# Attention block: V computed by token for all heads ahead of the pairs of heads, its context half inside the norm before it; only K and Q of the next pair between the steps of a pair

**Profile.** The page is one execution under the profiler, slowest core; times in us unless marked ns, Lnnn a source line. Parts: engine busy times, 40 slices in busy tenths (PEclk is TensorE's granted clock), DMA queues, the critical chain, the costliest instruction groups (busy, mean ns, idle before and its releaser), DMA issues.

```text
span 1719.5 us, 26045 instructions
## 1 busy us (share of the span) xinstructions
PE 1619.8 (94%) x9469; PEld 1302.4 (76%) x9469; DVE 730.9 (43%) x1392; ACT 737.7 (43%) x1117; POOL 806.3 (47%) x440
## 2 busy tenths in 40 slices
PE   4889999999999999999999899999987999999996
PEld 1775655769998988888887678888765788888885
DVE  2574795664447444344441544333432433332002
ACT  2532242546765455444322344444453544443221
POOL 1454334558788744444455332333325244444553
PEclk9899999999999999999999899999998899999998
DMA  8777777365565523232773212111203123333321
GB/s 320 247 211 209 214 220 212 123 196 170 173 189 157 148 95 98 88 96 83 290 266 111 60 33 79 44 43 43 79 25 98 60 90 95 98 98 91 100 79 49
DMA packets 70941, 222.62 MB, mean 129 GB/s; under 512 B 7888, under 2 KB 15568, under 8 KB 70608
## 3 DMA queue, kind: packets, MB, share of 16 engines
q1 hardware_dynamic: 68128, 213.62, 39.9%
q10 hardware_dynamic: 2736, 7.95, 1.3%
HBM read 216.03 MB, written 5.51 MB: 129 GB/s over the span
## 4 chain that ended last, share of the span: by engine, by line
PE 83%; DVE 6%; issue 4%; DMA 3%; ACT 2%; POOL 1%; DVEq 0%; ACTq 0%; POOLq 0%; SPq 0%
PE bank L1568 20%; PE bank L1569 20%; PE bank L1570 20%; PE bank L1802 3%; PE bank L1804 3%; PE bank L1803 3%; PE bank L1538 2%; PE bank L1880 2%; PE bank L1902 2%; PE bank L1890 1%; PE bank L1512 1%; DVE bank L1247 1%; DMA ada_raw<-in_mod_w 1%; DVE x_lat L1154 1%; PE bank L1583 1%
## 5 line engine op out<-in xcount | busy, mean ns | idle before, releaser
L616 POOL TENSOR_TENSOR w_lo<-w_raw,w_hi 128x1024 fp32r<-128x1024 f32 (+1 forms) x284 | 674.9, 2382 | 784.5 <-ACT w_hi L767 784.3
L767 ACT ACTIVATE w_hi<-w_raw 128x1024 fp32r<-128x1024 f32 (+1 forms) x284 | 294.3, 1037 | 197.9 <-PE bank L1570 186.9
L1568 PE MATMUL bank<-h_hi_lat,w_hi 128*128 128x512 f32 x864 | 340.2, 394 | 0.6 <-DVE u_lat L1271 0.6
L1569 PE MATMUL bank<-h_lo_lat,w_hi 128*128 128x512 f32 x864 | 339.2, 393 | 0.0
L1570 PE MATMUL bank<-h_hi_lat,w_lo 128*128 128x512 f32 x864 | 338.1, 391 | 0.0
L1568 PEld LDWEIGHTS bank<-h_hi_lat,w_hi 128*128 128x128 f32 x864 | 162.2, 188 | 50.3 <-issue 11.3
L1570 PEld LDWEIGHTS bank<-h_hi_lat,w_lo 128*128 128x128 f32 x864 | 162.3, 188 | 34.8
L1569 PEld LDWEIGHTS bank<-h_lo_lat,w_hi 128*128 128x128 f32 x864 | 162.3, 188 | 34.5
L1568 PE MATMUL bank<-h_hi_ctx,w_hi 128*128 128x256 f32 x560 | 163.6, 292 | 12.3 <-DVE h_lo_ctx L1178 8.1
L1569 PE MATMUL bank<-h_lo_ctx,w_hi 128*128 128x256 f32 x560 | 159.5, 285 | 0.0
L1570 PE MATMUL bank<-h_hi_ctx,w_lo 128*128 128x256 f32 x560 | 159.5, 285 | 0.0
(11 more groups left out here) (201 smaller groups left out, 2751.0 us busy)
## 6 DMA issues: line engine op xcount, KB each, us to landing
w_raw<-in_ffn_w_up SPq DMA_DIRECT2D x132, 512.0 KB, 3.6
ada_raw<-in_mod_w SPq DMA_DIRECT2D x52, 512.0 KB, 5.7
w_raw<-in_cv_w_pw SPq DMA_DIRECT2D x48, 512.0 KB, 5.4
w_raw<-in_ffn_w_down SPq DMA_DIRECT2D x48, 448.0 KB, 3.4
mod_rows<-in_mod_rows SPq DMA_DIRECT2D x32, 512.0 KB, 5.8
w_raw<-in_ffn_w_down SPq DMA_DIRECT2D x24, 512.0 KB, 3.6
w_raw<-in_na_w_qkv SPq DMA_DIRECT2D x24, 512.0 KB, 5.9
shifted_lat<-u_lat SPq DMA_DIRECT2D x32, 270.0 KB, 6.4
```

The lines of the kernel that those rows point to most:

```text
L616: pool.tensor_tensor(wlo[s][:, 0:kt * P], raw[s][:, 0:kt * P], whi[s][:, 0:kt * P].bitcast(F32), ALU.subtract).then_inc(w_lo, 1)
L767: act.activation(whi[s][:, 0:kt * P], raw[s][:, 0:kt * P], ACT.Copy).then_inc(w_hi, 1)
L1568: pe.matmul(b, whi[s][:, w], hi[:, a], start=(first and k == 0), stop=False)
L1569: pe.matmul(b, whi[s][:, w], lo[:, a], start=False, stop=False)
```

**Timings so far.**

| what | before |
|---|---|
| measured time, median of 3 runs (lowest, highest) | 1719.95 us (1717.3, 1726.01) |
| span of the profiled execution | 1719.5 us |
| TensorE matmul busy | 1619.8 us (94%), 9469 matmuls |
| VectorE busy | 730.9 us (43%) |
| ScalarE busy | 737.7 us (43%) |
| GpSimd busy | 806.3 us (47%) |
| chain that ended last, share on TensorE | 83% |
| granted TensorE clock | full in nearly all slices |

**Task.**

```python
def na_mixer(a_lat, a_ctx, w_qkv, w_o, rpb, with_ctx_queries):
    b, n, d = a_lat.shape
    rows = n // GRID_W                      # 8
    kh = min(NA_KH, rows)                   # 8
    qkv = (a_lat @ w_qkv).reshape(b, rows, GRID_W, 3, NA_HEADS, NA_HEAD_DIM)
    q_grid, k_grid, v_grid = qkv[..., 0, :, :], qkv[..., 1, :, :], qkv[..., 2, :, :]
    kv_c = (a_ctx @ w_qkv[:, d:]).reshape(b, a_ctx.shape[1], 2, NA_HEADS, NA_HEAD_DIM)
    k_c, v_c = kv_c[..., 0, :, :], kv_c[..., 1, :, :]
    ...
    def attend_row(r):
        ...
        s_loc = jnp.einsum('bnqhd,bknjhd->bhnqkj', q_row, k_slab,
                           preferred_element_type=jnp.float32) * scale + bias
        s_ctx = jnp.einsum('bnqhd,bchd->bhnqc', q_row, k_c,
                           preferred_element_type=jnp.float32) * scale
        s = jnp.concatenate([s_loc.reshape(b, NA_HEADS, NA_NCB, NA_KW, n_loc), s_ctx], axis=-1)
        p = jax.nn.softmax(s, axis=-1).astype(v_grid.dtype)
        p_loc = p[..., :n_loc].reshape(b, NA_HEADS, NA_NCB, NA_KW, kh, NA_KB_W)
        o = (jnp.einsum('bhnqkj,bknjhd->bnqhd', p_loc, v_slab)
             + jnp.einsum('bhnqc,bchd->bnqhd', p[..., n_loc:], v_c))
        return o.reshape(b, GRID_W, d)
    ...
# layer 1 in reference(): x has just left the FFN of layer 0
a_lat = modulate(rms_norm(x, mix_pre_g[i]), sh1, sc1)
a_ctx = modulate(rms_norm(h_ctx, mix_pre_g[i]), csh1, csc1)
y_lat, y_ctx = na_mixer(a_lat, a_ctx, na_w_qkv[j], na_w_o[j], na_rpb[j], not last)
x = x + g1 * rms_norm(y_lat, mix_post_g[i])
```

**Modification.**

- V of all heads is made in a phase of its own, by token: a chunk of 128 tokens of the activations is the stationary operand and half of V's features (512 columns of the weights) the moving one. The result needs neither windows nor turns. The weights of V are laid out for it on the host. The phase has three rounds of 4 weight blocks: context for half 1; context and latent for half 0; latent for half 1, for which the blocks of half 1 are loaded and split once more.
- The context products (16 parts of 6 matmuls) are set between the steps of the norm, 12 of them ahead of its second spread of the inverse root.
- For V by token the latent tokens are put in column order (8 rows of a column beside each other, beginning with the last 8 columns) by the scaling step of the norm. A chunk of 128 tokens is then 16 columns, and each block of queries sees two chunks. Bias and mask follow that order.
- K of the next pair is in places 0 to 4, Q in places 5 to 7; places 8 to 11 are empty, but for pairs 6 and 7, which hold parts of the output projection.
- On TensorE the pairs are written out one after the other, without a hardware loop.

```diff
...
-    phase("qkv", "qkv", LAT, KD // 2, [KD] * 6,
-          lambda it, j: w_block(na_w_qkv, it * (2 * P) + (2 - j % 3) * D + (j // 3) * P), ring=3)
+    phase("v", "v", LAT, len(V_HALVES), [KD] * 4,
+          lambda it, j: na_w_v[ds((V_HALVES[it] * 4 + j) * P, P), 0:KD * P])
+    phase("kq", "kq", LAT, KD // 2, [KD] * 4,
+          lambda it, j: w_block(na_w_qk, it * (2 * P) + (1 - j % 2) * D + (j // 2) * P))
...
-            kT = [sb(f"k{i}", L + C, on=g) for i in range(2)]
-            vT = [sb(f"v{i}", NB * NA_KH * KB_W + C, on=g) for i in range(2)]
-            vtok = [sb(f"v_by_token{i}", (2 * NB + 2) * P, on=g) for i in range(2)]
+            vtok = sb("v_by_token", (NB + 2) * D, on=g)
...
-        V_BANK, CTX_BANK, K_BANK, Q_BANK = bank[0], bank[1], bank[2], bank[0]
-        Q_FIRST = bank[3]
+        CTX_BANK, K_BANK, Q_BANK = bank[1], bank[2], bank[0]
+        V_CTX = {0: [bank[0], bank[1]], 1: [bank[2], bank[3]]}
+        V_LAT = {1: [bank[5], bank[7], bank[0], bank[1]], 2: [bank[2], bank[3], bank[4], bank[6]]}
         SCORES = [bank[5], bank[6]]
...
             def head_bias(m, hp):
                 if hp == 0:
                     pool.wait_ge(tab_in, m * 32 + 32)
                 for n in range(NB):
 
                     run = table[:, hp * RUN:(hp + 1) * RUN]
-                    rel = bass.AP(tensor=run.tensor, offset=run.offset + RUN - 1 - NA_KW - OFFS[n],
-                                  ap=[list(run.ap[0]), [-RPB_COLS, NA_KH], [-1, KB_W]])
+                    rel = bass.AP(tensor=run.tensor, offset=run.offset + RUN - 1 - NA_KW + EDGE,
...
+                    mk = bass.AP(tensor=mk.tensor, offset=mk.offset,
+                                 ap=[list(mk.ap[0]), [1, KB_W], [0, NA_KH]])
                     ins = pool.tensor_tensor(
-                        bias[hp][:, n * 512:n * 512 + 256].rearrange("p (k j) -> p k j", j=KB_W),
+                        bias[hp][:, n * 512:n * 512 + 256].rearrange("p (j k) -> p j k", k=NA_KH),
                         rel, mk, ALU.add)
                 ins.then_inc(bias_rdy, 1)
...
+            ph = phases["v"]
+            lo_first(ph, phases["down0l"])
+            for j in range(ph.per):
+                lo_ahead(ph, 0, j, False)
             pool.wait_ge(blk, ph.blk0)
...
             pool.wait_ge(bias_z, 2)
             pool.wait_ge(mask_in_s, 16)
-            lo_first(ph, phases["down0l"])
             head_bias(0, 0)
             head_bias(0, 1)
...
+            def v_ctx_out(it, c):
+
+                if it == 0:
+                    act.wait_ge(blk, ph.blk0 + ph.per)
+                else:
+                    act.wait_ge(v_pe, c + 1)
+                act.activation(v_rows(NB + c, V_HALVES[it]), V_CTX[it][c][:, :], ACT.Copy).then_inc(v_ctx_ev, 1)
...
-            ph = phases["qkv"]
-            hi_first(ph, phases["down0l"])
-
-            def v_out(q):
-
-                for n in range(NB):
-                    ins = act.activation(vT[q][:, n * WIN:(n + 1) * WIN].rearrange("p (r c) -> p r c", c=KB_W),
-                                         window(V_BANK[:, 0:L], n, 0, NA_KH), ACT.Copy)
-                ins.then_inc(kv_ev, 1)
-                act.activation(vT[q][:, NB * WIN:NB * WIN + C], CTX_BANK[:, C:2 * C], ACT.Copy).then_inc(kv_ev, 1)
+            root(fl, 1, RMS_EPS)
+            hi_of(ph, 1, 0, False)
+            hi_of(ph, 1, 1, False)
+            pairs_of(square_updated, fl)(0)
+            hi_of(ph, 1, 2, False)
+            pairs_of(square_updated, fl)(1)
+            pairs_of(square_updated, fl)(2)
+            hi_of(ph, 1, 3, False)
+            pairs_of(square_updated, fl)(3)
+            v_ctx_out(0, 0)
...
-                act.activation(qT[q][:, :].rearrange("p (n r c) -> p r n c", n=NB, c=NA_KW),
-                               b[:, 0:L].rearrange("p (r n c) -> p r n c", n=NB, c=NA_KW),
-                               ACT.Copy, scale=SCALE).then_inc(kv_ev, 1)
+            def q_out(q):
+
+                e = EDGE * NA_KH
...
-                        take((v_out, k_out, q_out)[t // 2], nxt[0], nxt[1], t // 2, nxt[2])
+                    if nxt and t == 3:
+                        take(k_out, nxt[0], nxt[1], 0, nxt[2])
+                    elif nxt and t == 5:
+                        take(q_out, nxt[0], nxt[1], 1, nxt[2])
...
-
-
-            def v_by_token(m, q, b):
-
-                w = 512 if b < 2 else 256
-                dve.wait_ge(vt_tr, m * 3 + (b + 1))
-                dve.tensor_copy(vtok[q][:, b * 512:b * 512 + w], V_TURNED[:, 0:w]).then_inc(vt_ev, 1)
+
+            def scale_by_chunk(ch, t):
+
+                for j in range(2):
+                    x = X[LAT][:, ds(t * (2 * L) + j * L, L)]
+                    gain = drv[:, ds(t * 2 + (ch.pre[0] + j), 1)]
+                    out = SQ[LAT][:, ds(t * (2 * L) + j * L, L)]
+                    for c0, c1, at0 in ((GRID_W - EDGE, GRID_W, 0), (0, GRID_W - EDGE, EDGE)):
+                        ins = dve.scalar_tensor_tensor(
+                            out[:, at0 * NA_KH:(at0 + c1 - c0) * NA_KH].rearrange("p (c r) -> p c r", r=NA_KH),
+                            by_column(x, c0, c1), gain, by_column(ch.rinv[:, 0:L], c0, c1), ALU.mult, ALU.mult)
...
+
+            recip(fl, 2)
+            for t in range(KD // 2):
+                scale_by_chunk(fl, t)
+            for t in range(KD // 2):
+                lo_pair(fl, t)
+
+            v = phases["v"]
+            for i, it in enumerate((1, 2)):
+                for c in range(NB):
+                    if c < NB - 1:
+                        dve.wait_ge(v_pe, 2 + i * (NB - 1) + c + 1)
+                    else:
+                        dve.wait_ge(blk, v.blk0 + (it + 1) * v.per)
+                    dve.tensor_copy(v_rows(c, V_HALVES[it]), V_LAT[it][c][:, :]).then_inc(v_lat_ev, 1)
 
...
-                split_wait(ph, 0, j)
-                products(CTX_BANK[:, (1 - j) * C:(2 - j) * C], C, ph.slot(j), KD, Hhi[CTX], Hlo[CTX], 0, True, True)
-
-            context_first(0)
-            stat_squares(fl)
-            context_first(1)
-
-
+            ph = phases["v"]
...
+                elif it == 1 and j == 0:
+                    pe.wait_ge(evac, ph.evac0 - 1 + c)
+                s, b = ph.slot(j), V_CTX[it][c][:, :]
+                for kk in range(2):
+                    k = 2 * j + kk
+                    a = slice(k * C + c * P, k * C + (c + 1) * P)
+                    w = slice(kk * HALF_F, (kk + 1) * HALF_F)
+                    pe.matmul(b, Hhi[CTX][:, a], whi[s][:, w], start=(k == 0), stop=False)
+                    pe.matmul(b, Hhi[CTX][:, a], wlo[s][:, w], start=False, stop=False)
+                    ins = pe.matmul(b, Hlo[CTX][:, a], whi[s][:, w], start=False, stop=(k == KD - 1))
+                if it == 0 and c == 1:
+                    ins.then_inc(blk, 1)
+                elif it == 1 and j == ph.per - 1:
+                    ins.then_inc(v_pe, 1)
+
+            def v_lat_done(ins, it, j, c):
+
+                if c == NB - 1:
...
+                for k in range(KD):
+                    s, w = ph.slot(k // 2), slice(k % 2 * HALF_F, (k % 2 + 1) * HALF_F)
+                    pe.wait_ge(h_hi, fl.h0 + k + 1)
+                    for c in range(NB):
+                        if k == 0 and c >= 2:
+                            pe.wait_ge(v_ctx_ev, c - 1)
+                        for part in (whi[s], wlo[s]):
+                            pe.matmul(V_LAT[it][c][:, :], chunk(Hhi[LAT], k, c),
+                                      part[:, w], start=(part is whi[s] and k == 0), stop=False)
+                for k in range(KD):
+                    s, w = ph.slot(k // 2), slice(k % 2 * HALF_F, (k % 2 + 1) * HALF_F)
+                    pe.wait_ge(h_lo, fl.h0 + k + 1)
+                    for c in range(NB):
+                        ins = pe.matmul(V_LAT[it][c][:, :], chunk(Hlo[LAT], k, c),
+                                        whi[s][:, w], start=False, stop=(k == KD - 1))
+                        if k % 2:
...
+            def v_parts(a, b):
+                for part in parts[a:b]:
+                    v_ctx(*part)
+
+            def update_squares(t):
+
+                for k in (2 * t, 2 * t + 1):
+                    pe.wait_ge(x_sq, fl.sq0 + k + 1)
+                    ins = by_quarter(SQ[LAT], k * L, k == 0, k == KD - 1)
+                if t == KD // 2 - 1:
+                    ins.then_inc(stat, 1)
+
+            v_parts(0, 1)
+            pe.wait_ge(summed, sum0["down0l"] + KD + 1)
+            by_quarter(acc[LAT], 0, True, True).then_inc(stat, 1)
+            v_parts(1, 2)
+            spread_inverse(fl, 1)
+            v_parts(2, 5)
+            update_squares(0)
+            v_parts(5, 7)
+            update_squares(1)
+            v_parts(7, 9)
+            update_squares(2)
+            v_parts(9, 11)
+            update_squares(3)
+            v_parts(11, 12)
+            spread_inverse(fl, 2)
+            v_parts(12, len(parts))
+            v_lat_as_made(1)
+            v_lat(2)
```

(205 more changed lines are left out.)

119 lines of the change are left out of this document (47 added, 72 removed).

**Forecast.** TensorE was taken to set the attention's time, busy 36.75 of 37 us per pair. Terms: -63 + 44 - 5.5 + 2.8 + 5 - 3.5 - 2 = -22 us, so 1699 us, range 1689 to 1716.

**After the run.** Run time went down by 1.1%.

The kernel takes 1704.69 us after the change (median of 4 runs, 1701.33 to 1706.25) and 1722.9 us before it (median of 4, 1717.3 to 1726.01). The ratio is 0.9889, 95% interval 0.9864 to 0.9913: 1.1% faster. The profiled executions differ by 15.1 us (1719.5 and 1704.4).

A forecast was written before the change was run, and what follows sets the result against it.

The forecast's parts named there:

- the norm: Norm ahead of the attention: takes in context V, 22 us, and grows by 5 us as ScalarE's squares queue behind weight splits.
- the turns of V: In each pair: three groups of turns leave TensorE, about 1.4 us off the pair's time.
- 0.7 us of new waits: In each pair, places 8 to 11 now empty: waits added to the pair's time, 0.7 us.
- the 54 of the forecast: Pairs 0 to 5 together: forecast to become 54 us shorter.
- The time from the last scores of a pair to the first of the next: End of a pair, places 8 to 11 empty: 7.3 us shrink to about 6.
- The strongest way to a slower kernel in the prediction: GpSimd's bias for the next pair: short strided runs take twice as long, 5 us more per pair, 1733 us; slower 0.08.
- Latent V ahead of the pairs: Phase before the attention pairs: 192 matmuls of 0.23 us on TensorE, +44 us.
- the first pair's start without turns: Start of the first pair, which no longer has turns: -3.5 us.
- The last two pairs and the output projection: Pairs 6 and 7 and the output projection: forecast to become 11 us shorter.
- the 2 us of fewer waits: Output projection: fewer waits, -2 us.

**Why the prediction was right, and which of its terms missed.**

The forecast was 1699 us, 22 us less than before, with a range of 1689 to 1716; the kernel takes 1704.69 us, 18 us less by the medians (ratio 0.9889, interval 0.9864 to 0.9913) and 15.1 us less between the two profiled executions. Direction and range held. The forecast had the norm right as the place of the gain; it had wrong what removing the turns of V is worth.

**The main cause.** The gain is that products of the context are now done inside the norm ahead of the attention, where TensorE had been idle or at a lower clock. V costs TensorE as many columns by token as by feature, so making it ahead of the pairs saves nothing by itself. But 22 us of context products now stand between the steps of the norm, where 5.6 us stood before, and the norm grew by only 3.6 us (27.6 to 31.3). TensorE's idle time there fell from 10.7 to 2.6 us, which took up 8.1 us. The remaining 5 us or so are an estimate for the clock, granted 0.70 before and 1.00 after: the 5.6 us of context products had taken 8.7 us, and the two spreads of the inverse root 2.08 us each, now 1.16 and 1.11. With the context products behind the norm, and their weight splits moved back with them, the kernel took 1728.4 us (ratio to before 1.0024, interval 1.0008 to 1.004): the whole gain gone. 4.0 us of that are a wait for weight splits that this variant adds. How much of the gain is idle time and how much clock, no run separates.

**Busy time would have said something else.** TensorE's busy time fell by 15.3 us over the launch (1619.8 to 1604.5), as much as the span, and its idle time did not fall at all (99.7 and 99.9 us). It looks as if the removed work were the gain. But the 8.1 us of idle time that left the norm came back in the pairs, about 1.1 us in each, where the turns had been. Only putting work back tells the two readings apart.

**The turns of V: counted as a gain, and none.** A pair (two heads) has 12 places between its steps in which TensorE does work of the next pair. Three of them, places 8 to 10, held the ten turns of V to token order; they are empty now. The forecast took 1.4 us per pair off for the turns, and put 0.7 us of new waits against them. The turns are 1.1 us of TensorE (put back, they add that much to its busy time), and TensorE waits 1.35 us in a pair, where it waited 0.25. So a pair became 8.3 us shorter, not 9.0. With ten turns of a constant tile put back into the same places of pairs 0 to 5 a pair took 28.7 us, as without them, and the kernel 1705.3. In this order of the places they fill time in which TensorE otherwise waits for the other engines. Pairs 0 to 5 gave 49.6 us instead of the 54 of the forecast, the largest miss.

**Where the new waits come from.** They are two. One is 0.69 us in place 8, between the turn of the probabilities and the product that needs ScalarE's copy of it, with nothing left between them; with the Q products moved one place later it appeared, again at 0.69 us, in the place that this left empty. The other, 0.67 us, starts at GpSimd, which writes the next pair's bias after this pair's last maximum. The time from the last scores of a pair to the first of the next shrank from 7.26 to 5.45 us (the forecast had about 6), and an operation on the bias takes 780 ns instead of 682. So the next pair's second maximum waits 0.91 us for the bias, and the division behind it, beside a weight split of GpSimd, takes 1.44 us instead of 0.49. With half of the bias left out a pair fell from 28.70 to 27.97 us, and both of these delays were gone, so the two are not separated; each is longer than TensorE's 0.67 us, so either alone may have been enough, which is an estimate. With the bias whole but Q one place later a pair fell to 27.97 us too. In both runs the whole kernel was faster by only 1.7 and 2.0 us, inside the spread. The strongest way to a slower kernel in the prediction was a bias that takes twice as long in short strided runs. It was the right place with a size too large: the operations got 14% longer, and the wait that hangs on the bias is 0.67 us per pair, not 5. Whether the order of its runs or VectorE beside it made it longer was not separated.

**The norm: about the right size, for a reason that was not the main one.** The forecast gave it 5 us, because ScalarE's squares would queue behind weight splits that wait for context parts; it grew by 3.6. TensorE waited only 1.3 us for squares, where it had waited 5.3. What grew is VectorE, which updates x without a gap between its operations: its eight additions took 1432 ns each instead of 866, 4.5 us in all; a faster first spread gave 0.9 of it back. Not all of this growth could have been avoided: between the two spreads (17.0 us before, 20.3 after) TensorE now has 18.8 us of busy time of its own, so quicker additions could have gained 1.5 us there at most. The longest addition took 2.88 us: it began at 963.57, GpSimd's weight split ran from 963.41 to 965.90, and the addition ended at 966.46. With products and splits of both kinds out of the norm the additions took 684 ns. The trace of the kernel before points to GpSimd: two additions from 954.77 on, beside GpSimd's work on the bias but beside no context product and no weight split of ScalarE, took 2.20 us together, and two from 958.20 on, with GpSimd idle, took 1.28. No run took GpSimd's splits away alone. The Trainium skill says the same in "SBUF — State Buffer", section "Who interferes with whom": a VectorE instruction with two inputs in SBUF contends with a GpSimd instruction that reads SBUF. The trace agrees, as the addition ended 0.56 us after the split.

**The other terms.** Latent V ahead of the pairs, with the start of the first pair, was forecast at +37.8 us and came to +38.7; 3.5 us of this term, for the first pair's start without turns, came from no row. The last two pairs and the output projection gave 8.1 us, not 11: the 2 us of fewer waits did not come. TensorE stood idle 4.6 us in this stretch before and 5.3 after; its longest wait now, 1.98 us, is in place 8 of pair 6, where the first part of the projection starts 0.1 us after ScalarE's copy of the last Q, whose bank it takes. The terms add up to -22.2 us, which from the median on the page before, 1719.95 us, gives 1697.8 and not 1699.

**What to carry to other kernels.**

Find the stretches in which the bounding engine waits for a serial chain (a norm, a softmax), and move work there that needs nothing from it; price it by the growth of that stretch, not by the work. Work taken out from between two dependent steps of a pipeline gains only down to the latency of the chain beside it, so follow each emptied place to the step that ends next. A fall in busy time is no proof that the removed work was the gain; put it back alone and see. And splits or copies moved beside a serial chain can lengthen the chain's own steps on another engine.

**What the runs showed of the hardware.**

- The clock in the norm. Before the change TensorE was busy 17.3 of 28.0 us there, and its granted clock was 0.70 of full; the spread of the inverse root took 2.08 us and most of the context products of 256 columns started 0.21 us apart, the last of them 0.12. With the context products in the gaps (28.8 of 31.4 us busy) the clock was 1.00 and the first spread took 1.16 us. With them behind the norm it was 0.63. So part of the added work was paid by a faster clock. The Trainium skill, "TensorE: Matmul & The Clock Gate", section "What's actually happening", has two levels, 1.2 GHz when idle and 2.4 GHz when busy; the two distances of 0.21 and 0.12 us agree.
- A division of VectorE, 128x512 from SBUF to SBUF, takes 0.49 us and took 1.44 us where it ran beside a weight split of GpSimd: from 1152.18 to 1153.62, with the split from 1150.95 to 1153.34. Where GpSimd worked on the bias beside it, it took 0.69 and 0.73 us.
